# Order of VectorE in the opening, banks of two gate rows, a sigmoid in place of Silu, and squares added on GpSimd

### Which function is being tuned?

```python
for layer in range(DEPTH):                       # DEPTH = 2
    px = modulate(rmsnorm(x, norm1_g[layer]), sh1, sc1) @ w_in[layer]
    pc = modulate(rmsnorm(xc, norm1_g[layer]), csh1, csc1) @ w_in[layer]
    m_lat, m_ctx = mlstm_mixer(px, pc, b_gate[layer], mlstm_norm_g[layer], need_ctx)
    x = x + g1 * merge_heads(px, m_lat, ...)     # conv_module ends in silu(yf); then @ w_out[layer]
    ...                                          # the context xc likewise in layer 0
    hx = modulate(rmsnorm(x, norm2_g[layer]), sh2, sc2)
    x = x + g2 * channel_mixer(hx, layer, ...)
    ...
return rmsnorm(x, final_norm_g)

def rmsnorm(x, g):
    return x * lax.rsqrt(jnp.mean(x * x, axis=-1, keepdims=True) + EPS) * g
```

### What does the change do?

In the opening, VectorE copies the modulation rows ahead of the first weight remainder, and forms the second weight remainder (of unit f) ahead of the first hL tile and no more behind it. The two gate row products of layer 0 (numbers 3 and 4 of its projections) get PSUM banks 3 and 5 to themselves and wait only for the gates. The Silu of layer 0's convolution becomes, as layer 1 had it, an affine step on VectorE, a Sigmoid on ScalarE and a product on VectorE. Of the squares of both second norms, GpSimd adds tiles 1 to 5 to tile 0, so that TensorE sums tiles 0, 6 and 7 only. In the heads' stage of both layers the first half chunk of the modulation is done ahead of the second running maximum.

```diff
         ssq_done = sem("ssq_done")
+        presum = sem("presum")
         root_ready = sem("root_ready")
...
+        PRESUMS = [5, 7, 12]
...
         EARLY = [GROUPS[1][0], GROUPS[1][0] + 1]
...
             if layer == 0:
-                return bank[2] if n == 2 else bank[n % 2]
+                return bank[{2: 2, 3: 3, 4: 5}[n]] if 2 <= n <= 4 else bank[n % 2]
             return bank[[2, 3, 4, 5, 0, 1, 6, 7][n] if n < 8 else n % 2]
...
                     pe.wait_ge(sq_ready[layer][i], k + 1)
+                    if layer and k == 0:
+                        pe.wait_ge(presum, PRESUMS[2])
                     last = mm(sum_bank(layer, i)[:, lo:hi], ones, sq[:, k, lo:hi], start=k == 0, stop=k == KT - 1)
...
                     pe.wait_ge(sq_ready[0][1], half_count(p, k))
+                    if k == 0:
+                        pe.wait_ge(presum, PRESUMS[p])
                     last = mm(half_sum_bank(p)[:, c], ones, sq[:, k, c], start=k == 0, stop=k == KT - 1)
...
                         pe.wait_ge(root_ready, norm_no(1, 0) + n - 4)
+                    elif layer == 0 and n <= 6:
+                        pe.wait_ge(proj_ready[0], 2 if n == 5 else 1)
                     elif layer == 0 or n >= 10:
...
                 for t in range(2 * MH):
-                    if t % 2:
+                    if t % 2 or t == 0:
                         mod_half_chunk(*head_unit(layer, t, 0))
...
                         running_max(t + 1)
-                    if t % 2 == 0:
+                    if t % 2 == 0 and t:
                         mod_half_chunk(*head_unit(layer, t, 0))
...
                         for m in range(4, KT):
+                            if p == 1:
+                                pe.wait_ge(xo_ready[0], half_count(0, m))
                             for n, k in enumerate([4, 5, 6, 7, 0, 1, 2, 3]):
...
                             last.then_inc(wout_mm[layer], 1)
-                            if p == 0 and m == 5:
-                                half_sum(0, range(4))
                             if p == 1 and m == 4:
-                                half_sum(0, range(6, KT))
-                        if p == 0:
-                            half_sum(0, range(4, 6))
+                                half_sum(0, (0, 6, 7))
                     pe.wait_ge(sq_ready[0][1], half_count(1, 4))
-                    half_sum(1, range(6))
                     return
...
                     last.then_inc(wout_mm[layer], 1)
-                    if m == KT - 2:
-                        norm_sum(layer, 1, range(KT - 2))
-                norm_sum(layer, 1, [KT - 2, KT - 1])
+                norm_sum(layer, 1, (0, KT - 2, KT - 1))
...
                             if p == 0 and k == 1:
-                                half_sum(1, range(6, KT))
+                                half_sum(1, (0, 6, 7))
                         if p == 1 and half == 0:
...
             nc.gpsimd.memset(zeros[:, :], 0.0).then_inc(zeros_made, 1)
+            added = [0]
...
+            def add_square(c, k):
...
+                if added[0]:
+                    gp.wait_ge(presum, added[0])
+                nc.gpsimd.tensor_tensor(sq[:, 0, c], sq[:, 0, c], sq[:, k, c], ALU.add).then_inc(presum, 1)
+                added[0] += 1
...
+            for k in range(1, 4):
+                gp.wait_ge(sq_ready[0][1], half_count(0, k))
+                add_square(slice(0, TOK), k)
+            for p in range(2):
+                for k in (4, 5):
+                    gp.wait_ge(sq_ready[0][1], half_count(p, k))
+                    add_square(HALVES[p], k)
+            for k in range(1, 6):
+                gp.wait_ge(sq_ready[1][1], k + 1)
+                add_square(HALVES[1], k)
             gp.wait_ge(route_ready, 1)
...
-            def conv_sigmoid():
-                for ct in range(2):
-                    sc.wait_ge(cnorm_ready, 2 + ct + 1)
-                    act_fn(csq[:, ct, CTX:TOK], acc2[:, ct, CTX:TOK], ACT.Sigmoid).then_inc(csil_ready[1], 1)
...
-            def conv_silu(layer):
+            def conv_sigmoid(layer):
                 lo, hi = cols(layer, False)
...
                     sc.wait_ge(cnorm_ready, 2 * layer + ct + 1)
-                    w = layer * 2 + ct
-                    act_fn(acc2[:, ct, lo:hi], acc2[:, ct, lo:hi], ACT.Silu, bias=vec[:, V_CB + w:V_CB + w + 1],
-                           scale=vec[:, V_CG + w:V_CG + w + 1]).then_inc(csil_ready[layer], 1)
+                    act_fn(csq[:, ct, lo:hi], acc2[:, ct, lo:hi], ACT.Sigmoid).then_inc(csil_ready[layer], 1)
...
                     if layer and (kind, i) == ("o", (0, LTB + 1)):
-                        conv_sigmoid()
+                        conv_sigmoid(layer)
                     if layer and kind == "g":
...
                 if layer == 0:
-                    conv_silu(layer)
+                    conv_sigmoid(layer)
                 if layer == 0:
...
                 for ct in range(2):
-                    sc.wait_ge(csil_ready[layer], 4 if layer else ct + 1)
+                    sc.wait_ge(csil_ready[layer], 4)
                     act_fn(y2[0][:, 2 + ct, lo:hi], acc2[:, ct, lo:hi], ACT.Copy).then_inc(csil_ready[layer], 1)
...
                 if layer == 0 and i == 0:
+                    mod_rows(0)
                     low_to(1)
-                    mod_rows(0)
                     mod_cols(0)
...
                     elif k >= 2:
+                        if layer == 0 and i == 0 and k == 2:
+                            low_to(AFTER_TILE[0])
                         low(k - 2)
-                        if layer == 0 and i == 0 and k - 2 in AFTER_TILE:
-                            low_to(AFTER_TILE[k - 2])
+                        if layer == 0 and i == 0 and k == 6:
+                            low_to(AFTER_TILE[4])
                         dve.wait_ge(h_ready[layer][i], k - 1)
...
                     normed = V.tensor_tensor(acc2[:, ct, lo:hi], acc2[:, ct, lo:hi], csq[:, ct, lo:hi], ALU.mult)
-                    if layer:
-                        link(normed)
-                        w = layer * 2 + ct
-                        normed = V.tensor_scalar(acc2[:, ct, lo:hi], acc2[:, ct, lo:hi], vec[:, V_CG + w:V_CG + w + 1],
-                                                 vec[:, V_CB + w:V_CB + w + 1], ALU.mult, ALU.add)
-                    normed.then_inc(cnorm_ready, 1)
-                if layer:
-                    dve.wait_ge(csil_ready[layer], 2)
-                    for ct in range(2):
-                        V.tensor_tensor(acc2[:, ct, lo:hi], acc2[:, ct, lo:hi], csq[:, ct, lo:hi],
-                                        ALU.mult).then_inc(csil_ready[layer], 1)
+                    link(normed)
+                    w = layer * 2 + ct
+                    V.tensor_scalar(acc2[:, ct, lo:hi], acc2[:, ct, lo:hi], vec[:, V_CG + w:V_CG + w + 1],
+                                    vec[:, V_CB + w:V_CB + w + 1], ALU.mult, ALU.add).then_inc(cnorm_ready, 1)
+                if layer == 0:
+                    low_to(place["o", layer, 1] + SPL)
+                dve.wait_ge(csil_ready[layer], 2)
+                for ct in range(2):
+                    V.tensor_tensor(acc2[:, ct, lo:hi], acc2[:, ct, lo:hi], csq[:, ct, lo:hi],
+                                    ALU.mult).then_inc(csil_ready[layer], 1)
                 low_to(place["o", layer, 1] + SPL)
...
                 for ct in range(2):
-                    dve.wait_ge(csil_ready[layer], 2 * layer + 2 + ct + 1)
+                    dve.wait_ge(csil_ready[layer], 4 + ct + 1)
                     V.tensor_tensor(y2[1][:, 2 + ct, lo:hi], acc2[:, ct, lo:hi], f(y2[0][:, 2 + ct, lo:hi]),
...
                 for ct in range(2):
```

### What does the profiler show before the change?

How to read it: one execution, slowest core, us unless ns; L and a number is a source line. 1 busy time by engine, 2 the same in 40 slices (tenths; PEclk the granted TensorE clock), 3 DMA queues, 4 the chain that set the end, 5 groups by cost and what they waited for, 6 DMA issues and landing times.

```text
span 1690.2 us, 22709 instructions
## 1 busy us (share of the span) xinstructions
PE 1636.1 (97%) x8733; PEld 1335.2 (79%) x8733; DVE 1130.4 (67%) x1236; ACT 895.3 (53%) x879; POOL 16.2 (1%) x16
## 2 busy tenths in 40 slices
PE   5899999999999999999999999999999999999997
PEld 2688757988888999989577878878787878878886
DVE  3785355632222333695557889898888889888888
ACT  3523532422122322554347777687777767777775
POOL 0000000000000000000000000000000000000020
PEclk9999999999999999999999999999999999999999
DMA  9535394344422222233856999999999999999994
GB/s 350 166 100 199 131 329 139 105 145 125 124 94 81 100 100 74 90 126 124 297 177 223 390 335 379 383 346 377 347 388 342 385 374 343 382 353 376 355 390 187
DMA packets 226539, 415.44 MB, mean 246 GB/s; under 512 B 8576, under 2 KB 90792, under 8 KB 226472
## 3 DMA queue, kind: packets, MB, share of 16 engines
q1 hardware_dynamic: 222864, 403.85, 67.1%
q0 software_dynamic: 1584, 5.77, 0.9%
q10 hardware_dynamic: 2024, 4.87, 0.7%
HBM read 403.45 MB, written 11.01 MB: 245 GB/s over the span
## 4 chain that ended last, share of the span: by engine, by line
PE 89%; DVE 4%; ACT 3%; DMA 1%; issue 1%; ACTq 0%; DVEq 0%; SPq 0%
PE bank L1093 17%; PE bank L649 13%; PE bank L650 12%; PE bank L651 12%; PE bank L1134 9%; PE bank L1097 9%; PE bank L1140 5%; PE bank L674 2%; PE bank L819 2%; DVE wL L2196 1%; PE bank L1062 1%; PE bank L802 1%; DMA raw<-in_w_in_dram 1%; ACT wH L1214 1%; ACT wH L1561 1%
## 5 line engine op out<-in xcount | busy, mean ns | idle before, releaser
L2196 DVE TENSOR_TENSOR wL<-raw,wH 128x2048 fp32r<-128x2048 f32 x262 | 594.9, 2289 | 85.3 <-ACT wH L1561 84.4
L1561 ACT ACTIVATE wH<-raw 128x2048 fp32r<-128x2048 f32 x262 | 500.1, 1917 | 137.0 <-PE bank L1097 62.0
L1093 PE MATMUL bank<-wH,hTeH 128*128 128x512 f32 x704 | 281.0, 399 | 1.4 <-ACT wH L1561 1.4
L1093 PE MATMUL bank<-wH,hTeL 128*128 128x512 f32 x704 | 278.2, 395 | 0.0
L1641 DVE TENSOR_TENSOR wL<-raw,wH 128x2048 fp32r<-128x2048 f32 (+1 forms) x67 | 151.1, 2258 | 167.0 <-ACT wH L1214 166.7
L649 PE MATMUL bank<-hH,wH 128*128 128x512 f32 (+1 forms) x624 | 232.2, 372 | 7.0 <-DVE wL L1641 6.7
L650 PE MATMUL bank<-hL,wH 128*128 128x512 f32 (+1 forms) x624 | 230.9, 370 | 0.0
L651 PE MATMUL bank<-hH,wL 128*128 128x512 f32 (+1 forms) x624 | 230.8, 370 | 0.0
L1214 ACT ACTIVATE wH<-raw 128x2048 fp32r<-128x2048 f32 (+1 forms) x67 | 126.0, 1884 | 144.6 <-PE bank L651 132.2
L1097 PE MATMUL bank<-wL,hTeH 128*128 128x512 f32 x704 | 193.3, 396 | 1.2 <-DVE wL L2196 1.2
L1097 PEld LDWEIGHTS bank<-wL,hTeH 128*128 128x128 f32 x704 | 131.4, 187 | 35.8 <-DVE wL L2196 4.2
(11 more groups left out here) (289 smaller groups left out, 2092.6 us busy)
## 6 DMA issues: line engine op xcount, KB each, us to landing
raw<-in_moe_w_gate_up_dram SPq DMA_DIRECT2D x160, 1024.0 KB
raw<-in_moe_w_down_dram SPq DMA_DIRECT2D x88, 1024.0 KB
raw<-in_w_mod_dram SPq DMA_DIRECT2D x48, 1024.0 KB
raw<-in_w_in_dram SPq DMA_DIRECT2D x22, 1024.0 KB
raw<-in_ffn_w_gate_up_dram SPq DMA_DIRECT2D x44, 512.0 KB
raw<-in_moe_w_gate_up_dram SPq DMA_DIRECT2D x32, 512.0 KB
raw<-in_ffn_w_down_dram SPq DMA_DIRECT2D x11, 1024.0 KB
raw<-in_w_out_dram SPq DMA_DIRECT2D x8, 1024.0 KB
```

The lines of the kernel that those rows point to most:

```text
L1093: mm(o, hTe[m][:, k, :], w[:, i, :], start=k == 0 and m == 0, stop=False)
L1561: act_fn(wH[:, half, :], raw[:, r, :], ACT.Copy).then_inc(high_ready, 1)
L2196: V.tensor_tensor(wL[:, half, :], raw[:, r, :], f(wH[:, half, :]), ALU.subtract).then_inc(unit_ready, 1)
```

### How fast was the old version?

| | |
|---|---|
| time, median of 3 runs | 1696.69 us (1696.45 to 1696.89) |
| profiled execution, its own time | 1692.11 us |
| its span | 1690.2 us |
| TensorE matmul busy | 1636.1 us (97%), 8733 instructions |
| VectorE busy | 1130.4 us (67%), 1236 instructions |
| ScalarE busy | 895.3 us (53%), 879 instructions |
| GpSimd busy | 16.2 us (1%), 16 instructions |
| chain that ended last | PE 89%, DVE 4%, ACT 3%, DMA 1%, issue 1% |
| mean granted TensorE clock | 0.991 |

### What was expected?

TensorE, busy for 97% of the span, was taken to bound the kernel. Terms 4.2 + 4.4 + 2.8 + 1.8 = 13.2 us, less 1.2 us, gave 12 us: 1684.7 us, between 1680.5 and 1689.5.

### Faster or slower?

Faster: a run takes 1.0% less time than it did.

The kernel after takes 1679.72 us in the median (1678.06 to 1679.77 us), that of before 1696.79 us. The ratio is 0.9899, with an interval from 0.9887 to 0.9911, so the change gives 17.1 us (15.1 to 19.2 us).

A forecast was written before the change was run, and what follows sets the result against it.

The forecast's parts named there:

- the gate rows were priced at their wait: Opening, layer 0's gate rows: TensorE's wait of 1.66 us for a bank goes, counted as 1.66 us.
- VectorE's order in the opening: Opening: modulation rows copied earlier let the first projection start near 43.2 us and not 45.89 us, 2.6 us.
- The second norms: Second norms: ten tile sums fewer in layer 0, about 4.4 us; five fewer in layer 1, about 2.8 us; no new gap.
- The heads: Heads of both layers: the half chunk fills part of the 1.47 us wait, about 0.9 us each, 1.8 us in all.
- Silu as a sigmoid: Layer 0's convolution: dropping Silu relieves ScalarE and adds to VectorE, off TensorE's path; gain nothing.
- The deduction of 1.2 us: Taken off the 13.2 us sum for GpSimd slowing VectorE and for gains that wait elsewhere.
- The rival price of 3.5 us for an addition: Second norms: 128x256 GpSimd additions at 3.5 us make sums late, some 14 and 4 us; about 1700 us; slower 0.04.

### Why was the prediction wrong, and what in it was right?

**The main cause of the outcome.** The change gains 17.1 us because four pieces of TensorE's program became shorter (the opening, the gate rows, the heads and the second norms), 12.1 us when the two kernels' matmuls are set side by side, and because a wait of TensorE at layer 0's gate rows, 1.65 us long, had in the usual execution, by the medians, also cost it some 3 us of half clock behind the wait. With the gate rows' wait taken away alone, the kernel gained 4.4 us (2.9 to 5.9 us) where the wait itself is 1.65 us; with the wait left and filled by seven products that nothing reads, it gained 2.9 us (1.4 to 4.2 us). How many executions pay it is not shown: of four profiled executions that hold the wait, one does.

**The step that failed: the gate rows were priced at their wait, 1.66 us.** The forecast took the wait as the whole cost, since in the profile that it read the clock behind it stayed at full speed. That execution took 1692.11 us, while the median was 1696.69 us. The forecast took its sum from the one and subtracted it from the other. The difference of 4.6 us was in sight, and it was a term: of 53 executions of the kernel before, only 4 were as fast as the profiled one. In an execution of 1696.08 us the granted clock fell to 0.5 behind the same wait, and TensorE lost 3.0 us there. The term that was given as 1.66 us measured 4.4 us. The Trainium skill, "TensorE: Matmul & The Clock Gate", section "What's actually happening", says that the half rate is the default and that activity releases it, by a monitor that runs on its own time, so that the point of change differs from run to run. Two traces of one kernel agree: the same wait of about 1.65 us was followed by a clock of 1.00 in one and of 0.50 in the other.

**VectorE's order in the opening: right.** The forecast had TensorE's first projection at 43.2 us for 45.89 us, 2.6 us earlier. It started at 42.96 us; against the second profiled execution of before, that of 1696.08 us (45.54 us), that is 2.6 us.

**The second norms: right in size, one step wrong.** Forecast were 4.4 us in layer 0 and 2.8 us in layer 1, from 15 sums fewer on TensorE. Matched matmul by matmul, TensorE gained 4.3 and 2.8 us, counted behind the last sum. No gap opened in front of the dense mixer. In layer 1 the sums of tiles 0 and 6 were to fit into the wait for the last tile's square; instead all three sums come behind a wait of 0.64 us for GpSimd's last addition, and this end takes 0.4 us longer than before. The last output tile starts 3.3 us earlier and not 2.7, as a wait for a square between the sums before it went too, which the forecast did not count:

```profile
872.25 0.70 PE L688 MATMUL bank<-sq,const 128*128 128x256 f32 x2 [0.41 <-ACT sq L1232]
```

The two nearly cancel, so layer 1's size is partly luck. With the norms' part alone the kernel gained 9.3 us (6.4 to 12.0 us), which holds the 7.2 us forecast.

**The heads: half right.** Forecast was 0.9 us in each layer, from a half chunk of the modulation moved into TensorE's wait. Layer 0 gave 0.9 us: its wait fell from 1.47 to 0.61 us. Layer 1 gave nearly nothing, though its wait fell as well. The line of TensorE's wait there, first of the kernel before in the execution of 1696.08 us, then of the kernel after, with the values' products that follow:

```profile
809.77 0.69 PE L808 MATMUL bank<-rowsg,const 8*128 8x256 f32 x2 [2.37 <-ACT prob L1409]
...
813.39 2.33 PE L819 MATMUL bank<-vtok,prob 128*128 128x129 f32 x14
```

```profile
797.53 0.69 PE L817 MATMUL bank<-rowsg,const 8*128 8x256 f32 x2 [1.38 <-ACT prob L1425]
...
799.33 3.25 PE L828 MATMUL bank<-vtok,prob 128*128 128x129 f32 x14
```

The wait is 1.0 us shorter. The clock is at half in both, for as long (798.9 to 802.3 us after, 811.1 to 814.5 us before), but after the change more of it lies on the values' products, which take 3.25 us and not 2.33 us, and TensorE waits 0.17 us more for ScalarE behind them; of the 1.0 us, 0.6 us is left at the next values' products. Most of that goes at the end of the stage, in a wait for a piece of a weight matrix that the kernel before does not have:

```profile
835.24 1.07 PE L677 MATMUL bank<-raw,condz 128*32 128x512 f32 x8 [0.40 <-DMA raw<-in_w_mod_dram]
```

In the end layer 1's heads give 0.1 us.

**Silu as a sigmoid: nothing, as forecast, but only by the trace.** TensorE's wait ahead of the heads' scores is 1.46 us before and after. The opening with the gate rows, the norms and the heads, each alone, add up to 5.4 + 9.3 + 2.7 = 17.4 us beside the 17.1 us, but that they meet so closely is luck: each of the three has an interval of several us and holds the clock of its own executions. The sigmoid was not tried alone.

**The deduction of 1.2 us for GpSimd in VectorE's way and for gains that wait elsewhere: the size fits, the cause in part.** The parts, without the clock at the gate rows, came to 12.1 us and not to 13.2 us. Of what was missing, 0.8 us was missing at the heads, where 0.4 us did come back as a wait elsewhere, and 0.3 us at the gate rows, whose forecast was the wait in full. GpSimd in VectorE's way cost TensorE nothing that the trace shows. The rival price of 3.5 us for an addition, by which the change would have lost, was far off: the 128x256 addition took 0.73 us, and TensorE's only wait for GpSimd was 0.64 us. One hL tile beside an addition took 0.96 us and not 0.48 us, and nothing waited for it.

**Where the range went wrong.** Its lower end, 1680.5 us, allowed 16.2 us. The sum of the parts was 13.2 us, less a deduction of 1.2 us; with 3 us more for the clock at the gate rows the same sum gives 15.0 us and a forecast of about 1681.7 us, with a range that, as wide as it was, would have held the result. Most of the 2 us that are left is chance: 0.9 us is a stretch at half clock in layer 1's routing, which is 3.4 us long in four of the eight profiled executions and 6.8 us in the other four, and 0.7 us is by how much the execution of 1696.08 us lies under the median.

Put together, from the execution of before that took 1696.08 us to that of after, TensorE gains:

| where | us |
|---|---|
| first projection earlier | 2.6 |
| gate rows' wait, less 0.3 lost ahead of it | 1.4 |
| half clock behind that wait, from the first gate row on | 3.1 |
| heads of layer 0 | 0.9 |
| second norm of layer 0 | 4.3 |
| heads of layer 1 | 0.1 |
| second norm of layer 1 | 2.8 |
| half clock during the routing, shorter | 0.9 |
| smaller differences | 0.2 |
| sum (the spans differ by 16.3) | 16.3 |

### What carries over to other kernels?

Before a sum is taken from a profile, compare the profiled execution's own time with the median: if it is faster than nearly all others, something that the others pay is missing from every row of it, and the mean clocks of the two are the first thing to lay side by side. On TensorE a short wait is priced as its length plus what the clock may lose behind it, which here was nearly twice the wait in the one profiled execution that lost it. Where such a wait can't be removed, products that nobody reads are a cheap test of whether the clock hangs on it: seven of them gave 2.9 us here.

### What did the runs show of the hardware?

A wait of TensorE of 1.65 us with small products of 16 rows behind it was followed by about 6.8 us at half clock in one execution, and by none in another of the same program and in two of kernels that do the same up to there, with waits of 1.64 to 1.66 us.

VectorE's hL beside a GpSimd addition, in layer 0's second norm after the change; the first line is GpSimd's, the others VectorE's, from two timelines:

```profile
303.32 0.97 POOL L1179 TENSOR_TENSOR sq<-sq 128x256 f32<-128x256 f32 x1 [3.73 <-ACT sq L1294]
```

```profile
302.70 0.47 DVE L1946 SCALAR_TENSOR_TENSOR hL<-hpre,mod,hH 128x256 fp32r<-128x256 f32 x1
303.21 0.48 DVE L1962 SCALAR_TENSOR_TENSOR hpre<-xT,amp,rstd 128x256 f32<-128x256 f32 x1
303.61 0.96 DVE L1946 SCALAR_TENSOR_TENSOR hL<-hpre,mod,hH 128x256 fp32r<-128x256 f32 x1
```

The hL that starts during the addition takes twice its time, and the addition, which starts during the hpre, 0.97 us for 0.73 us elsewhere; the hpre, first of the three, takes its usual 0.48 us. The same three durations stand in the execution of the norms' part alone. The Trainium skill, "GPSIMD Engine Reference", section "Key points", says that GpSimd shares its SBUF interfaces with VectorE and that the two contend when VectorE's instruction has two SBUF inputs; the hL, which reads hpre and hH, agrees.
